# Five moves of order in a two-block transformer kernel: last row groups, head splits, memory transposes, late broadcast, MoBA softmax

## The edit

Five moves, none of which adds or drops a product:

1. `last_rows` takes the groups in the order (0,0), (1,0), (0,1), (1,1), with the transposes of the first column half (four of t=0, then four of t=1) between them, all ahead of the whole last group; all transposes of the second half go to `rest_of_x`. ScalarE copies the first four transposes before the mean squares.
2. In the head, ScalarE and VectorE split the late parts of the first two halves, and ScalarE makes both mean squares, before the copies of transposes 4 to 7; VectorE makes the scale before the late parts of halves 2 and 3.
3. The memory's transposes go from step 2 to step 3 of the first stage (six steps are written out instead of four, and the loop is shorter); they wait for the sums of step 3.
4. In the late stage (the first of the second block) the broadcast goes from between the third and fourth wide product to the middle of the third, and VectorE makes its diagonal one split earlier.
5. In MoBA the softmax groups are taken in a row, with the splits moved around them. GpSimd's constants start 16 halves later.

```diff
-            return 2 if n else 4
+            return 2 if n else 6
...
-            pool.wait_ge(sem["half_done"], 2 * ffns[3][0])
+            pool.wait_ge(sem["half_done"], 2 * ffns[3][0] + 16)
...
             def norm(gain):                                          # ScalarE
-                c.next("residual", 2)
+                xT_his(gain, xT_hi, ks=range(4))
+                c.next("residual", 3)
                 mean_square(0)
-                xT_his(gain, xT_hi, ks=range(4))
-                c.next("residual", 2)
+                c.next("residual")
                 mean_square(1)
                 xT_his(gain, xT_hi, ks=range(4, KD))
                 split()
...
                     memory_squares()
-                    ffn_step(f, 2, after_hidden=lambda: xT_his(COL_OF["mem"], memT_hi, by_bank=True))
-                    ffn_step(f, 3)
+                    ffn_step(f, 2)
+                    ffn_step(f, 3, after_hidden=lambda: xT_his(COL_OF["mem"], memT_hi, by_bank=True))
+                    ffn_step(f, 4)
+                    ffn_step(f, 5)
...
             first_split(1, early, "first_hi_ready")                  # ScalarE's head
-            xT_his(COL_OF["ffn1"], xT_hi, ks=range(4, KD))
             act.wait_ge(raw_ready[0], landed[0])
             first_split(0, late, "hi_ready")
             first_split(1, late, "hi_ready")
+            act.wait_ge(sem["x_loaded"], 16)
+            act.wait_ge(sem["x1_loaded"], 16)
+            mean_square(0)
+            mean_square(1)
+            xT_his(COL_OF["ffn1"], xT_hi, ks=range(4, KD))
             act.wait_ge(sem["second_part_loaded"], 16)
             first_split(2, early, "first_hi_ready")
             first_split(3, early, "first_hi_ready")
-            act.wait_ge(sem["x_loaded"], 16)
-            act.wait_ge(sem["x1_loaded"], 16)
-            mean_square(0)
             act.wait_ge(raw_ready[1], landed[1])
             first_split(2, late, "hi_ready")
             first_split(3, late, "hi_ready")
-            mean_square(1)
...
-            for n in range(2):                                       # ScalarE in MoBA
-                next(soft)
+            for n in range(2):
+                for _ in range(3):
+                    next(soft)
...
-                for t, n in ((0, 0), (0, 1), (1, 0)):                # VectorE, add_residual
+                for t, n in ((0, 0), (1, 0), (0, 1)):
...
                     split(i, base + 1)                               # VectorE, step 0
-                    split(i, base + 2)
                     if late:
                         second_norm()
+                    split(i, base + 2)
                     scale_copy(4)
...
             first_split(1, early, "first_hi_ready", 2, "first_lo_ready")   # VectorE's head
-            xT_los(COL_OF["ffn1"], xT_hi, xT_lo, ks=range(4, KD))
             first_split(0, late, "hi_ready", 1, "lo_ready")
             first_split(1, late, "hi_ready", 2, "lo_ready")
+            xT_los(COL_OF["ffn1"], xT_hi, xT_lo, ks=range(4, KD))
             first_split(2, early, "first_hi_ready", 3, "first_lo_ready")
             first_split(3, early, "first_hi_ready", 4, "first_lo_ready")
+            rstd_of_both()
             first_split(2, late, "hi_ready", 3, "lo_ready")
             first_split(3, late, "hi_ready", 4, "lo_ready")
             v_next[0] = 4
             splits(LEAD - 4)
-            rstd_of_both()
             diagonal()
...
-            next(soft)                                               # VectorE in MoBA
-            next(soft)
+            for _ in range(3):
+                next(soft)
             splits(2)
...
+            for _ in soft:
+                pass
+            for _ in range(2):
+                next(norms)
+                next(norms)
+                splits(2)
             for _ in norms:
                 pass
+            splits(2)
...
             def rest_of_x():
-                c.next("residual")
-                x_transposes(0, (7,))
-                x_transposes(1, range(4, 8))
+                c.next("residual", 2)
+                for t in range(NT):
+                    x_transposes(t, range(4, KD))
...
                 group(0, 0, (0, 1))                                  # last_rows
+                group(1, 0, (0, 1))
+                c.next("residual")
+                x_transposes(0, range(4))
                 group(0, 1, (0, 1))
                 c.next("residual")
-                x_transposes(0, range(4))
-                group(1, 0, (0, 1))
-                c.next("residual")
-                x_transposes(0, (4, 5))
-                group(1, 1, (0,))
-                c.next("residual")
-                x_transposes(0, (6,))
                 x_transposes(1, range(4))
-                group(1, 1, (1,))
+                group(1, 1, (0, 1))
...
                     for n in range(4):                               # gate_up
-                        if j == 1 and n == (3 if late else 1):
+                        if j == 1 and n == 1 and not late:
                             scale_broadcast(4)
-                        if j == 3 and i is None and n in (0, 2):
+                        if j == 4 and i is None and n in (0, 2):
                             c.next("xT_lo_ready", 2)
...
-                        wide(v + n, n, i)
+                        wide(v + n, n, i, between=(lambda: scale_broadcast(4)) if late and j == 1 and n == 2 else None)
...
-                    down(j - 1, v0 + 6 * j + 2, between=memory if j == 2 else None)
+                    down(j - 1, v0 + 6 * j + 2, between=memory if j == 3 else None)
...
             def memory():
                 c.next("mem_normed", 2)
-                pe.wait_ge(sem["gate_summed"], 3)
-                pe.wait_ge(sem["up_summed"], 3)
+                pe.wait_ge(sem["gate_summed"], 4)
+                pe.wait_ge(sem["up_summed"], 4)
```

More of the change, by code:

```diff
@@ L799, in _ @@
             for n in range(2):
-                next(soft)
+                for _ in range(3):
+                    next(soft)
                 evac_nat(v + 14 + 2 * n, v_sb[:, :, n * T:(n + 1) * T], 6 + n)
                 splits(2)
-            next(soft)
             evac(v + 18, mem_k[:, 0:2, :], 6, src=halves(bank[:, 6, :]))
             splits(2)
-            next(soft)
             evac(v + 20, mem_k[:, 2:4, :], 7, src=halves(bank[:, 7, :]))
-            for _ in soft:
-                pass
             probT_copies(MOBA_GROUPS, 0)
@@ L1131, in ffn @@
                     memory_scale()
-                    ffn_step(f, 2, after_hidden=lambda: xT_los(COL_OF["mem"], memT_hi, memT_lo, by_bank=True))
-                    ffn_step(f, 3)
+                    ffn_step(f, 2)
+                    ffn_step(f, 3, after_hidden=lambda: xT_los(COL_OF["mem"], memT_hi, memT_lo, by_bank=True))
+                    ffn_step(f, 4)
+                    ffn_step(f, 5)
                 with dve.Fori(0, (NJ - 1 - first_j) // 2) as i:
@@ L1613, in wide_product, with wide @@
                 return last
-            def wide(v, b, i):
+            def wide(v, b, i, between=None):
                 split_ready(v, i)
                 for k in range(KD):
+                    if k == 4 and between is not None:
+                        between()
                     last = wide_product(v, b, k)
```

## The computation

```python
def swiglu(x, w_gate, w_up, w_down):
    return (jax.nn.silu(x @ w_gate) * (x @ w_up)) @ w_down

mem_n = rmsnorm(mem, mem_norm)
for l in range(DEPTH):                                   # DEPTH = 2, D_FF = 2816
    x = x + 0.5 * swiglu(rmsnorm(x, ffn1_norm[l]), ffn1_w_gate[l], ffn1_w_up[l], ffn1_w_down[l])
    h = rmsnorm(x, mix_norm[l])
    x = x + even_mixer(...) if l % 2 == 0 else x + odd_mixer(...)   # conv + window attention; MoBA
    x = x + memory_cross_attention(rmsnorm(x, xa_norm[l]), mem_n, xa_w_q[l], xa_w_kv[l], xa_w_o[l])
    x = x + 0.5 * swiglu(rmsnorm(x, ffn2_norm[l]), ffn2_w_gate[l], ffn2_w_up[l], ffn2_w_down[l])
first = rmsnorm(x, final_norm)

h = first                                                # the second block, one layer
h = h + 0.5 * _swiglu(_rmsnorm(h, ffn1_norm), ffn1_w_in, ffn1_w_out)
...                                                      # conv module and gated linear attention
h = h + 0.5 * _swiglu(_rmsnorm(h, ffn2_norm), ffn2_w_in, ffn2_w_out)
h = h + sigmoid(_rmsnorm(h, ple_norm) @ ple_w_gate) * (p @ ple_w_proj)
out = _rmsnorm(h, final_norm)
```

## Where the time went without the edit

| What | Value |
| --- | --- |
| Median of 3 runs | 1610.01 us |
| The profiled execution's own time | 1612.29 us |
| Its span | 1610.6 us |
| TensorE (PE) busy | 1573.1 us (98%) |
| TensorE weight loads (PEld) busy | 1370.5 us (85%) |
| VectorE (DVE) busy | 1129.3 us (70%) |
| ScalarE (ACT) busy | 831.7 us (52%) |
| Mean granted clock of TensorE | 0.993 |
| Chain that ended last, by engine | PE 87%, DVE 7%, ACT 3% |

### Profiler output for the unedited kernel

How to read it: one execution, slowest core, us unless ns; L and a number is a source line. 1 busy time by engine, 2 the same in 40 slices (tenths; PEclk the granted TensorE clock), 3 DMA queues, 4 the chain that set the end, 5 groups by cost and what they waited for, 6 DMA issues and landing times.

```text
span 1610.6 us, 23784 instructions
## 1 busy us (share of the span) xinstructions
PE 1573.1 (98%) x9061; PEld 1370.5 (85%) x9061; DVE 1129.3 (70%) x1605; ACT 831.7 (52%) x1164; POOL 80.0 (5%) x139
## 2 busy tenths in 40 slices
PE   7999999999999999999999999999999999999997
PEld 6788899888888888889988888878888998788885
DVE  6776668667667676675766867677666796776666
ACT  5554555555555555455555555455544641554454
POOL 0400002000000000000002800000000000000000
PEclk9999999999999999999999999999999999999999
DMA  7756553545555565554434565646555451465551
GB/s 259 244 180 208 183 182 128 184 136 181 184 195 171 169 222 173 197 185 159 148 131 131 185 221 171 205 151 209 197 194 170 127 181 34 138 209 208 182 185 51
DMA packets 208528, 280.60 MB, mean 174 GB/s; under 512 B 5183, under 2 KB 183785, under 8 KB 208457
## 3 DMA queue, kind: packets, MB, share of 16 engines
q1 hardware_dynamic: 206080, 274.50, 51.1%
q0 software_dynamic: 1360, 3.80, 0.8%
q10 hardware_dynamic: 1016, 1.32, 0.3%
HBM read 278.55 MB, written 2.63 MB: 175 GB/s over the span
## 4 chain that ended last, share of the span: by engine, by line
PE 87%; DVE 7%; ACT 3%; issue 1%; DMA 1%; DVEq 0%; ACTq 0%
PE bank L1559 37%; PE bank L1610 29%; PE bank L1609 13%; DVE w_lo L947 3%; PE bank L1612 2%; PE bank L2041 2%; ACT w_hi L522 1%; PE bank L1666 1%; PE bank L1819 1%; PE bank L1790 1%; ACT xT L550 1%; PE bank L1808 0%; DVE xT L987 0%; DMA raw<-in_xa_w_q 0%; PE bank L1711 0%
## 5 line engine op out<-in xcount | busy, mean ns | idle before, releaser
L947 DVE TENSOR_TENSOR w_lo<-raw,w_hi 128x1024 fp32r<-128x1024 f32 x514 | 616.2, 1228 | 228.0 <-ACT w_hi L522 227.0
L1610 PE MATMUL bank<-xT,w_hi 128*128 128x512 f32 x2112 | 737.5, 398 | 5.1 <-DVE arena L1059 3.4
L522 ACT ACTIVATE w_hi<-raw 128x1024 fp32r<-128x1024 f32 x514 | 527.0, 1051 | 147.8 <-PE bank L1610 83.7
L1609 PE MATMUL bank<-xT,w_lo 128*128 128x256 f32 x1848 | 516.8, 280 | 0.6 <-DVE w_lo L1216 0.6
L1610 PEld LDWEIGHTS bank<-xT,w_hi 128*128 128x128 f32 x2112 | 383.9, 188 | 81.7 <-DVE arena L1059 4.0
L1609 PEld LDWEIGHTS bank<-xT,w_lo 128*128 128x128 f32 x1848 | 349.4, 189 | 13.6 <-DVE w_lo L1216 0.9
L1559 PE MATMUL bank<-w_hi,hid_hi 128*128 128x512 f32 x528 | 208.6, 395 | 2.9 <-DVE w_lo L947 2.9
L1559 PE MATMUL bank<-w_lo,hid_hi 128*128 128x512 f32 x528 | 206.6, 391 | 0.0
L1559 PE MATMUL bank<-w_hi,hid_lo 128*128 128x512 f32 x528 | 206.6, 391 | 0.0
L1559 PE MATMUL bank<-xT,w_hi 128*128 128x256 f32 x800 | 146.6, 285 | 1.9 <-DVE w_lo L947 1.1
L1559 PEld LDWEIGHTS bank<-xT,w_hi 128*128 128x128 f32 x800 | 124.6, 191 | 4.9 <-issue 3.1
(11 more groups left out here) (263 smaller groups left out, 1641.4 us busy)
## 6 DMA issues: line engine op xcount, KB each, us to landing
raw<-in_ffn_w_down SPq DMA_DIRECT2D x44, 1024.0 KB, 5.5
raw<-in_ffn_w_in SPq DMA_DIRECT2D x44, 1024.0 KB, 5.1
raw<-in_ffn_w_gate SPq DMA_DIRECT2D x43, 1024.0 KB, 5.4
raw<-in_ffn_w_up SPq DMA_DIRECT2D x43, 1024.0 KB, 5.4
raw<-in_ffn_w_out SPq DMA_DIRECT2D x22, 1024.0 KB, 5.3
raw<-in_w_in SPq DMA_DIRECT2D x10, 1024.0 KB, 5.3
raw<-in_xa_w_kv SPq DMA_DIRECT2D x8, 1024.0 KB, 5.8
raw<-in_od_w_in SPq DMA_DIRECT2D x8, 1024.0 KB, 5.4
```

The lines of the kernel that those rows point to most:

```text
L522: act.activation(hi, src, ACT.Copy).then_inc(sem["hi_ready"], 1)
L947: dve.tensor_tensor(lo, src, hi.bitcast(F32), ALU.subtract).then_inc(sem["lo_ready"], 1)
L1609: pe.matmul(bank[:, b, T:2 * T], lo, xT_hi[:, k, :], start=False, stop=False)
L1610: last = pe.matmul(bank[:, b, :], hi, xT[:, k, :, :], start=k == 0, stop=k == KD - 1)
```

## Forecast, written ahead of the run

TensorE, busy 98% of the span, was taken to bound the kernel. Memory 5, head 2.5, late stage 1.3 and row order 2 summed to 10.8 us, taken as 9 us: 1601 us, range 1595.5 to 1607.

## Timing with the edit

Faster: a run takes 1.1% less time than it did.

| | Median | Runs |
| --- | --- | --- |
| Before | 1609.78 us | 4 (1608.8 to 1612.07) |
| After | 1593.29 us | 4 (1590.9 to 1594.08) |

The ratio is 0.9891 with a 95% interval of 0.9878 to 0.9904: 16.5 us faster, beyond the range that was given (1595.5 to 1607 us). The profiled execution after took 1594.08 us, its span is 1592.4 us, and its mean granted clock is 0.996.

What follows compares the result with a forecast made beforehand.

Steps and rivals of the forecast that it cites:

- The memory's transposes: First stage, up sum of step 2: one step later VectorE has caught up; 3 us of the 4.0 us wait, 2 us clock.
- MoBA and GpSimd: MoBA's softmax order and GpSimd's later start of its constants: nothing counted.
- TensorE bounds the kernel: Whole kernel: TensorE is busy 98% of the span; the change can only take back its waits and slow products behind them.
- The head: First gate sum: late splits and mean squares fill part of ScalarE's 3.56 us hole; 1.5 us of wait, 1 us of clock.
- The late stage: Rows' lo part: earlier broadcast cuts the wait from 2.9 to 1.6 us, 1.3 us counted; 1.75 us of clock may stay.
- The row order: Stage ends: first transposes ahead of a whole last group, so copies overlap it; 2 of 3.2 us of residual waits.
- The other side (1613 us): Head's held-back copies and VectorE's late splits bring stalls with slow clock; ends near 1613 us; slower by over 0.2%: 0.05.
- the 1.8 us that were taken off the sum for later splits: Sum of 10.8 us taken as 9 us, as some returns in waits for splits arriving later relative to TensorE.

## Looking back

### Why the prediction was right in direction and too small

The kernel got 16.5 us faster where 9 us were forecast. The main cause is a sum of many small places where TensorE no longer waits or starts its products closer together, and the largest share is that of the new row order at the stage ends, which the forecast had at 2 us. It had MoBA and GpSimd at nothing, and it had the waits at the memory's transposes falling, which they did not. Measured by putting moves back: the row order is worth 5.6 us (1598.86 us with the old one), and MoBA's order, GpSimd's later start and the late broadcast together 4.5 us (1597.76 us). Moving the memory is worth 4.1 us (1597.35 us with it back), and the head's order alone nothing (1592.55 us with the old one). With the head at -0.7 us the four prices add up to 13.5 us. The other 3 us were not isolated. The traces point to the clock: the working TensorE lost 7.9 us to it before and 2.7 us after, and two of the falls before, at the first mixer's end and in the late stage, 1.7 us each, came back in the trace of no kernel with a move put back. That moves act together is a rival that was not tried, since no two of these four were put back at once. The runs of one kernel lie 2 to 5 us apart, so the split is good to one or two microseconds a term.

Step by step:

- **TensorE bounds the kernel, and only its waits and slow products can be won.** Right in what bounds it: TensorE is busy 98% of the span before and after. But its busy time fell by 10.1 us (1573.1 to 1563.0 us) with the same 9,061 products, and only 5.2 us of that is clock. The rest, about 5 us, is products that start closer together, for which the forecast had no term.
- **The memory's transposes: VectorE is behind because it normalised the memory, has caught up one step later, and 3 us of the wait and 2 us of the clock are won.** This is the step that failed. The wait was 4.0 us before and 4.4 us after, and the clock fell behind it as before (0.86 over 25 us). The 3.5 us of lost TensorE time that the forecast read there was too much too: part of the 6.8 us at half clock fell into the wait, and the working TensorE lost 2.8 us before and 2.7 us after. VectorE and ScalarE had not caught up, since each step's loads are issued only when the lo parts of older halves are made, and a late split makes a late load: after the change, the load of up weights that the wait ended with was issued at 64.9 us, when such a lo part was made, and took 7.2 us to land, and the transposes could start at 75.2 us. With the transposes one step later still the wait was 2.7 us, because a gate load took 11.5 us beside GpSimd's transfers; with those transfers started after 109 us as well the load took 6.9 us, the wait was gone and the kernel took 1587.32 us. Idle time of VectorE in ordinary steps was not enough to argue from: the lateness travels through the ring of raw buffers, in which the loads land, and the DMA engines. What the move did win is that TensorE came to the transposes one step further on: with them back in step 2 the wait was 6.5 us and the kernel took 4.1 us longer. So the 5 us that the forecast had for this move came near, but as a wait that did not grow, not as one that fell.
- **The head: 1.5 us of wait and 1 us of clock.** TensorE did gain there, 4.35 us at its 108th product. Only 2.5 us of that is the head's order; the other 1.7 us is clock, which did not fall with the old head either (1.00 in 24 to 45 us). And with the old head the kernel took the same time, and the memory's transposes started at 75.23 instead of 75.22 us: the gain was spent on a longer wait at the next meeting with VectorE. The forecast counted a local gain without following it to that wait. ScalarE and VectorE, which set its end, had lost their lead at a gate load that took 12.0 us to land: ScalarE came to it at 34.3 us with the new head and at about 34.2 us with the old one.
- **The late stage: the wait falls from 2.9 to 1.6 us, the clock behind it may stay.** Right for the wait, 1.5 us. The clock did not fall in the changed kernel's profile, 1.6 us more; with the old order put back the wait was 2.9 us and the clock did not fall either, so that part is not the move's own.
- **The row order: 2 of the 3.2 us of residual waits.** Mis-sized, and for another reason than given. Residual waits were 2.9 us with the new order and 2.9 us with the old one put back, but the order is worth 5.6 us, some 0.3 to 0.7 us at each of eleven stage ends. With the old order put back TensorE waited 2.0 us in 12 places for copies of the next stage's operand, and with the new one not at all: at the end of the third feed-forward stage the copies start 1.5 instead of 1.1 us before the stage's first product. The rest lies in TensorE's busy time, where the traces show fewer changes between transposes and products; what each is worth was not tried apart.
- **MoBA and GpSimd: nothing counted.** Mis-sized: with the old MoBA order, GpSimd's old start and the old broadcast put back TensorE lost 1.5 us in MoBA, where 1.1 us of listed waits for VectorE vanished, and 1.8 us at the fourth feed-forward stage, where GpSimd had started. Beside GpSimd's multiplications VectorE's short instructions of the root took 0.32 instead of 0.16 us, and TensorE waited for the first gate sum, 1.6 us before the change, 1.5 us with the old start put back and not at all in the changed kernel. The Trainium skill, "SBUF — State Buffer", section "Who interferes with whom", says that VectorE and GpSimd share a pair of ports and that an instruction of VectorE with two inputs in SBUF contends with GpSimd's reads; the trace agrees for the short instructions with two inputs, which took twice as long, but those with one input took twice as long as well.
- **The other side (1613 us)** did not come: the one stall made longer by the change, at the memory's transposes, grew by 0.4 us. Nor did the 1.8 us that were taken off the sum for later splits: TensorE's waits for the lo parts fell from 5.0 to 3.3 us.

### What to carry to other kernels

A local gain has to be followed to the next place where the engines meet: the 2.5 us that TensorE won in the head were spent on its next wait for VectorE, while about half a microsecond at each of eleven stage ends came through. When an engine behind a ring of load buffers is late, do not count on it to catch up by its idle time; look at when its next loads are issued, how long they take to land, and what other transfers run beside them. And an engine that nobody waits for, here GpSimd, can slow the one that everybody waits for.

### What the runs showed of the hardware

- The clock falls unevenly behind waits of similar length. A wait of 1.8 us in the head was followed by half clock in the kernel before (0.92 over 21 us) and not with the old head in the changed kernel (1.00); 2.9 us at the late stage was followed by it in the kernel before and not with the old order put back; at the first mixer's end 2.0 us before the change and 2.8 us with the memory in step 4 and GpSimd late were followed by it, 1.7 to 1.9 us in the other kernels were not; 4.0 to 6.5 us at the memory's transposes were followed by it in all five traces that have such a wait, and 1.8 and 2.7 us there were not. It need not come in every run: the changed kernel took 1590.9 us at a mean clock of 0.999, like the traces without such a fall, and 1594.08 us at 0.996.
- A 1 MB load takes 5 to 6 us in this kernel, but 12.0 us in the crowded head and 11.5 us beside GpSimd's transfer, against 6.9 us with that transfer moved away. The Trainium skill, "DMA: Bandwidth & Descriptors", section "Queues, rings and completion order", says that each DMA engine takes turns between the queues that have work for it; the second landing agrees with that, as GpSimd's transfer is in another queue, though no run here separates queues from sheer load; in the head nearly all packets are of the one queue of the loads (5657 of 5658 in 10 to 36 us), so there the long landing does not come from turns between queues.
- VectorE's shortest instructions suffer most beside GpSimd: 0.32 instead of 0.16 us for 128 x 2 elements, while the splits of 128 x 1024 in the same stretch took 1.21 to 1.32 us before the change and 1.23 to 1.42 us with GpSimd's old start put back, against 1.23 us on average.
